# Gate and up products of the FFN: two moving halves side by side in one 512-column product per weight slice

### Which function is being tuned?

```python
h = rms_norm(x, norm_ffn[i])
x = x + swiglu(h, ffn_w_gate[i], ffn_w_up[i], ffn_w_down[i])      # layers 0 and 1
...
h = causal_depthwise_conv(rms_norm_2(x, g) @ w_up, dw_w, dw_b)    # layer 2
gate, up = h[..., :D_FF_2], h[..., D_FF_2:]
return (jax.nn.silu(gate) * up) @ w_down
```

### Which lines change?

`xh` and `xl` become the two halves of one tile `xhl`. In each step after a layer's first, a slice of the high weights multiplies both in one product of 512 columns, whose result fills a whole bank: left half for `xh`, right half for `xl`. The slice of the low weights times `xh` is added to the left half by a product of 256 columns. Gate and up each get a bank of their own, in two pairs of banks (4 and 5, 6 and 7) used in turn. DVE adds the two halves of each bank into `gs` and `us` (a reduction over a pair of elements 256 columns apart), and the tanh, the convolution and the gated product read these. Gate and up are signalled apart. The first step of a layer keeps its 256-column products, in the new banks. The loops of PE, ACT and DVE are unrolled by six instead of three, and PE waits for bank 7 (`mem_out`) ahead of each FFN.

```diff
--- before.py
+++ after.py
@@ -250,8 +250,8 @@
         wh = [sb(f"wh{s}", [P, 2048], F32R) for s in range(3)]
         wl = [sb(f"wl{s}", [P, 2048], F32R) for s in range(3)]
         xt = sb("x_tok", [P, NT, D])
-        xh = sb("xh", [P, KD, SEQ], F32R)
-        xl = sb("xl", [P, KD, SEQ], F32R)
+        xhl = sb("xhl", [P, 2, KD, SEQ], F32R)
+        xh, xl = xhl[:, 0, :, :], xhl[:, 1, :, :]
         mh = sb("mh", [P, KD, SEQ], F32R)
         ml = sb("ml", [P, KD, SEQ], F32R)
         km = sb("k_mem", [P, KD, SEQ])
@@ -309,6 +309,8 @@
         ga = at_("ga", [P, SEQ])
         cg = [at_(f"cg{s}", [P, SEQ]) for s in range(3)]
         cu = [at_(f"cu{s}", [P, SEQ]) for s in range(3)]
+        gs = at_("gs", [P, SEQ])
+        us = at_("us", [P, SEQ])

         XN = 9 * D * 4
         xn = at_("xn", [P, NT, D], off=XN)
...
@@ -602,23 +605,29 @@

                     s = (m0 + jj) % 3
                     n, m = n0 + j, m0 + j
+
+                    def conv_start(half, src, dst):
+                        c2 = C_DW + 2 * NF2 + half * STEPS
+                        cb = C_DW + 3 * NF2 + half * STEPS
+                        act.activation(dst[:, :], src[:, :], ACT.Identity, scale=col[:, bass.ds(j + c2, 1)],
+                                       bias=col[:, bass.ds(j + cb, 1)]).then_inc(conv_in, 1)
+
+                    act.wait_ge(gate_sum, m + 1)
+                    if layer < 2:
+                        act.activation(th[s][:, :], gs[:, :], ACT.Tanh, scale=0.5).then_inc(tanh_done, 1)
+                    else:
+                        conv_start(0, gs, cg[s])
+                        act.wait_ge(conv_tap, 4 * (j + 1) - 2)
+                        act.activation(th[s][:, :], cg[s][:, :], ACT.Tanh, scale=0.5).then_inc(tanh_done, 1)
+                        act.wait_ge(up_sum, m + 1)
+                        conv_start(1, us, cu[s])
                     act.wait_ge(block_used, n + 1)
-                    b = bank[4 + s]
-                    if layer < 2:
-                        act.activation(th[s][:, :], b[:, 0:SEQ], ACT.Tanh, scale=0.5).then_inc(tanh_done, 1)
-                    else:
-                        for half, dst in ((0, cg[s]), (1, cu[s])):
-                            c2 = C_DW + 2 * NF2 + half * STEPS
-                            cb = C_DW + 3 * NF2 + half * STEPS
-                            act.activation(dst[:, :], b[:, half * SEQ:(half + 1) * SEQ], ACT.Identity,
-                                           scale=col[:, bass.ds(j + c2, 1)],
-                                           bias=col[:, bass.ds(j + cb, 1)]).then_inc(conv_in, 1)

                     def next_weights():

                         if i is not None or jj + 3 < STEPS:
                             ns = (n0 + jj) % 3
-                            act.wait_ge(raw_full[ns], 32 * ((n0 + jj) // 3 + 2) + (0 if i is None else 32 * i))
+                            act.wait_ge(raw_full[ns], 32 * ((n0 + jj) // 3 + 2) + (0 if i is None else 64 * i))
                             act.activation(wh[ns][:, :], raw[ns][:, :], ACT.Copy).then_inc(hi_done, 1)
                         else:
                             hi(n0 + jj + 3)
...
@@ -640,14 +644,14 @@
                         next_weights()
                     if i is not None or jj + 2 < STEPS:
                         s2_ = (m0 + jj + 2) % 3
-                        q = 16 * ((m0 + jj + 2) // 3 + 1) + (0 if i is None else 16 * i)
+                        q = 16 * ((m0 + jj + 2) // 3 + 1) + (0 if i is None else 32 * i)
                         dhi(s2_, m + 2, q)

                 dhi(m0 % 3, m0, 16 * (m0 // 3 + 1))
                 step(0, None, 0)
-                with act.Fori(0, LOOPED // 3) as i:
-                    for s in range(1, 4):
-                        step(3 * i + s, i, s)
+                with act.Fori(0, LOOPED // 6) as i:
+                    for s in range(1, 7):
+                        step(6 * i + s, i, s)
                 for j in range(LOOPED + 1, STEPS):
                     step(j, None, j)

@@ -1034,19 +1038,33 @@
                 def step(j, i, jj):
                     s = (m0 + jj) % 3
                     n, m = n0 + j, m0 + j
-                    g, u = bank[4 + s][:, 0:SEQ], bank[4 + s][:, SEQ:2 * SEQ]
+                    pair = bank[4 + 2 * (jj % 2)], bank[5 + 2 * (jj % 2)]
+
+                    def taps(half, src, dst):
+                        dve.wait_ge(conv_in, 2 * j + half + 1)
+                        for back in (1, 2):
+                            if back == 2:
+                                dve.wait_ge(conv_tap, 4 * j + 2 * half + 1)
+                            c = C_DW + (2 - back) * NF2 + half * STEPS
+                            dve.scalar_tensor_tensor(
+                                out=dst[:, back:SEQ], in0=src[:, 0:SEQ - back],
+                                scalar=col[:, bass.ds(j + c, 1)], in1=dst[:, back:SEQ],
+                                op0=ALU.mult, op1=ALU.add).then_inc(conv_tap, 1)
+
+
+                    dve.wait_ge(gate_done, m + 1)
+                    dve.tensor_reduce(gs[:, :], pair[0][:, :].rearrange("p (a s) -> p s a", a=2), AX.X, ALU.add) \
+                       .then_inc(gate_sum, 1)
+                    dve.wait_ge(gate_sum, m + 1)
                     if layer == 2:
-
-                        dve.wait_ge(conv_in, 2 * j + 2)
-                        for half, (src, dst) in enumerate(((g, cg[s]), (u, cu[s]))):
-                            for back in (1, 2):
-                                if back == 2:
-                                    dve.wait_ge(conv_tap, 4 * j + 2 * half + 1)
-                                c = C_DW + (2 - back) * NF2 + half * STEPS
-                                dve.scalar_tensor_tensor(
-                                    out=dst[:, back:SEQ], in0=src[:, 0:SEQ - back],
-                                    scalar=col[:, bass.ds(j + c, 1)], in1=dst[:, back:SEQ],
-                                    op0=ALU.mult, op1=ALU.add).then_inc(conv_tap, 1)
+                        taps(0, gs, cg[s])
+                    dve.wait_ge(block_used, n + 1)
+                    dve.tensor_reduce(us[:, :], pair[1][:, :].rearrange("p (a s) -> p s a", a=2), AX.X, ALU.add) \
+                       .then_inc(up_sum, 1)
+                    dve.wait_ge(up_sum, m + 1)
+                    g, u = gs[:, :], us[:, :]
+                    if layer == 2:
+                        taps(1, us, cu[s])
                         dve.wait_ge(conv_tap, 4 * j + 4)
                         g, u = cg[s][:, :], cu[s][:, :]
                     dve.wait_ge(tanh_done, m + 1)
@@ -1074,9 +1092,9 @@
                     next_weights()

                 step(0, None, 0)
-                with dve.Fori(0, LOOPED // 3) as i:
-                    for s in range(1, 4):
-                        step(3 * i + s, i, s)
+                with dve.Fori(0, LOOPED // 6) as i:
+                    for s in range(1, 7):
+                        step(6 * i + s, i, s)
                 for j in range(LOOPED + 1, STEPS):
                     step(j, None, j)

...
@@ -1717,19 +1735,39 @@
                 n0, m0 = at[f"ffn{layer}"], STEPS * layer
                 if layer == 0:
                     pe.wait_ge(cols_done, 2)
+                pe.wait_ge(mem_out, (1, 4, 8)[layer])
+
+                def first_up():
+
+                    pe.wait_ge(lo_done, n0 + 1)
+                    for of_lo in (False, True):
+                        for k in range(KD):
+                            pe.wait_ge(t_lo if of_lo else t_hi, KD * e + k + 1)
+                            for half in range(2):
+                                o = bank[4 + half][:, of_lo * SEQ:(of_lo + 1) * SEQ]
+                                a = (2 * k + half) * P
+                                for w_ in ((wh,) if of_lo else (wh, wl)):
+                                    ins = pe.matmul(o, w_[n0 % 3][:, a:a + P], (xl if of_lo else xh)[:, k, :],
+                                                    start=not of_lo and k == 0 and w_ is wh, stop=True,
+                                                    skip_group_check=True)
+                                if of_lo and k == KD - 1:
+                                    ins.then_inc((gate_done, block_used)[half], 1)

                 def up(j, jj):
                     n, m = n0 + j, m0 + j
-                    ns, s = (n0 + jj) % 3, (m0 + jj) % 3
+                    ns = (n0 + jj) % 3
                     pe.wait_ge(lo_done, n + 1)

                     pe.wait_ge(prod_done, m + 1)
                     for half in range(2):
+                        b = bank[4 + 2 * (jj % 2) + half]
                         for k in range(KD):
                             a = (2 * k + half) * P
-                            ins = three(bank[4 + s][:, half * SEQ:(half + 1) * SEQ], wh[ns][:, a:a + P],
-                                        wl[ns][:, a:a + P], xh[:, k, :], xl[:, k, :], k == 0, k == KD - 1)
-                    ins.then_inc(block_used, 1)
```

(26 more changed lines are left out.)

### What does the profiler show before the change?

How to read it: one execution, slowest core, us unless ns; L and a number is a source line. 1 busy time by engine, 2 the same in 40 slices (tenths; PEclk the granted TensorE clock), 3 DMA queues, 4 the chain that set the end, 5 groups by cost and what they waited for, 6 DMA issues and landing times.

```text
span 977.6 us, 16715 instructions
## 1 busy us (share of the span) xinstructions
PE 932.3 (95%) x6380; PEld 849.3 (87%) x6380; DVE 538.5 (55%) x882; ACT 475.7 (49%) x767; POOL 337.6 (35%) x188
## 2 busy tenths in 40 slices
PE   3899999999999999999999999998999989999996
PEld 3899999999977799999999999586798789999995
DVE  3884444335454664443345486765564576666655
ACT  4753444434554464444334452467444465555542
POOL 1364433340000045333442369800100164444441
PEclk9999999999999999999999999688999999999999
DMA  9677666632431568666554665201343477566601
GB/s 303 197 233 219 193 193 185 184 116 80 157 120 45 173 201 251 193 185 182 180 183 131 174 156 185 86 2 44 129 173 86 147 207 211 179 182 193 193 22 43
DMA packets 187405, 154.33 MB, mean 158 GB/s; under 512 B 6573, under 2 KB 172685, under 8 KB 187357
## 3 DMA queue, kind: packets, MB, share of 16 engines
q1 hardware_dynamic: 184941, 148.67, 49.8%
q0 software_dynamic: 752, 2.39, 0.9%
q10 hardware_dynamic: 1664, 2.60, 0.8%
HBM read 152.04 MB, written 1.05 MB: 157 GB/s over the span
## 4 chain that ended last, share of the span: by engine, by line
PE 83%; DVE 6%; ACT 4%; issue 2%; POOL 2%; DMA 1%; ACTq 1%; SPq 0%; DVEq 0%
PE bank L1620 24%; PE bank L1622 24%; PE bank L1621 24%; DVE wl L964 2%; DMA raw<-in_pool_w 1%; PE bank L2038 1%; PE bank L1712 1%; PE bank L1637 1%; ACT wh L555 1%; PE bank L1932 1%; ACTq L826 1%; PE bank L1931 1%; PE bank L2176 1%; POOL st L1511 1%; PE bank L2077 1%
## 5 line engine op out<-in xcount | busy, mean ns | idle before, releaser
L1531 POOL TENSOR_TENSOR dl<-draw,dh 128x1024 fp32r<-128x1024 f32 x66 | 239.6, 3632 | 291.5 <-ACT dh L599 291.5
L1620 PE MATMUL bank<-xh,wh 128*128 128x256 f32 x1192 | 337.9, 284 | 1.3 <-DVE xl L1182 0.7
L1622 PE MATMUL bank<-xh,wl 128*128 128x256 f32 x1192 | 337.1, 283 | 0.0
L1621 PE MATMUL bank<-xl,wh 128*128 128x256 f32 x1192 | 337.1, 283 | 0.0
L1620 PEld LDWEIGHTS bank<-xh,wh 128*128 128x128 f32 x1192 | 227.5, 191 | 5.1 <-DVE wl L964 1.2
L1621 PEld LDWEIGHTS bank<-xl,wh 128*128 128x128 f32 x1192 | 227.5, 191 | 2.7
L1622 PEld LDWEIGHTS bank<-xh,wl 128*128 128x128 f32 x1192 | 227.9, 191 | 0.1
L964 DVE TENSOR_TENSOR wl<-raw,wh 128x2048 fp32r<-128x2048 f32 (+5 forms) x53 | 113.5, 2148 | 56.6 <-ACT wh L555 56.6
L1064 DVE TENSOR_TENSOR wl<-raw,wh 128x2048 fp32r<-128x2048 f32 x57 | 137.4, 2410 | 1.4 <-ACT wh L622 1.4
L622 ACT ACTIVATE wh<-raw 128x2048 fp32r<-128x2048 f32 x57 | 108.7, 1907 | 7.8 <-DMA raw<-in_ffn_w_up 7.7
L1620 PE MATMUL bank<-dh,hh 128*128 128x512 f32 x264 | 104.7, 397 | 3.5 <-DVE hl L1070 3.5
(11 more groups left out here) (297 smaller groups left out, 1440.6 us busy)
## 6 DMA issues: line engine op xcount, KB each, us to landing
raw<-in_ffn_w_up SPq DMA_DIRECT2D x88, 512.0 KB, 6.1
draw<-in_ffn_w_down SPq DMA_DIRECT2D x66, 512.0 KB, 3.5
raw<-in_ffn_w_gate SPq DMA_DIRECT2D x44, 512.0 KB, 5.3
raw<-in_w_in SPq DMA_DIRECT2D x18, 512.0 KB, 5.1
raw<-in_xattn_wk SPq DMA_DIRECT2D x8, 512.0 KB, 4.7
raw<-in_mla_w_o SPq DMA_DIRECT2D x8, 512.0 KB, 4.0
raw<-in_xattn_wv SPq DMA_DIRECT2D x8, 512.0 KB, 4.5
raw<-in_w_out SPq DMA_DIRECT2D x8, 512.0 KB, 4.6
```

What stands on the lines that cost most here:

```text
L1531: pool.tensor_tensor(dl[s][:, :], draw[s][:, :], dh[s][:, :].bitcast(F32), ALU.subtract) \
L1620: pe.matmul(outp, a_hi, b_hi, start=start, stop=False, **kw)
L1621: pe.matmul(outp, a_hi, b_lo, start=False, stop=False, **kw)
L1622: return pe.matmul(outp, a_lo, b_hi, start=False, stop=stop, **kw)
```

### How long did it take before?

| | before |
|---|---|
| time, median of 3 runs | 987.71 us (987.04 to 988.75) |
| profiled execution: its time / its span | 979.36 us / 977.6 us |
| PE busy | 932.3 us (95%), 6380 matmuls |
| PEld (weight loads, overlapping PE) | 849.3 us (87%) |
| DVE / ACT / POOL busy | 538.5 (55%) / 475.7 (49%) / 337.6 us (35%) |
| chain that ended last, by engine | PE 83%, DVE 6%, ACT 4% |

### What happened to the run time?

Slower: a run takes 3.3% more time than it did.

| | before | after |
|---|---|---|
| time, median | 988.23 us (4 runs) | 1020.05 us (4 runs, 1019.56 to 1023.36) |
| ratio after / before | | 1.0331, 95% interval 1.0293 to 1.037 |
| profiled execution: its time / its span | 979.36 / 977.6 us | 1020.01 / 1018.3 us |
| granted clock of the profiled execution | 0.978 | 0.967 |

The kernel became 31.8 us slower.

A forecast was written before the change was run, and what follows sets the result against it. TensorE was taken to bound the FFN steps, busy 172.79 of 173.00 us. Gate and up at 5.65 instead of 5.75 us, 0.1 us less in each of 63 steps, gain 6 us: 982 us forecast, range 979 to 987.

The forecast's parts named there:

- One 512-column product costs 0.233 to 0.234 us, so a step's gate and up take 5.65 us instead of 5.75.: FFN steps on TensorE: 16 products of 512 columns and 16 of 256 replace 48 of 256, 0.1 us less a step.
- the way to a slower kernel that was named: 512-column products, operand in two runs, result across the bank, stream worse: 0.25 us each, 0.17 us lost a step, 998 us.
- The up sum stays hidden behind products.: FFN steps: the up sum, at most 0.85 us on DVE, lengthens the way to `hl` but stays hidden.
- DVE has room for 1.7 us a step, so that 63 steps gain alike.: FFN steps: DVE, busy 79.93 of 173 us, has room for two sums of at most 0.85 us each per step.
- Layers 0 and 1 bring two thirds of 6 us.: FFN steps, each layer's first left as it is: 0.1 us less a step, 63 steps gaining 6 us together.

### Why was the prediction wrong?

The forecast was 982 us; the kernel took 1020.05 us, 3.3% over the time before.

The main cause: in layer 2, whose gate and up go through a convolution, the change made the serial round of DVE and ACT in each step (from one split of the next weights to the next) 9.83 us long, and that round, instead of TensorE, set the step, which had been 8.55 us. With the change undone in layer 2 alone the kernel took 983.36 us, against 985.20 before on the same chip; with the change kept in layer 2 alone it took 1017.50 us. With everything of the change in place and only DVE's weight split in layer 2 cut from 2048 to 512 columns, its round fell to 8.34 us, TensorE no longer stopped, and the kernel took 988.57 us.

- *One 512-column product costs 0.233 to 0.234 us, so a step's gate and up take 5.65 us instead of 5.75.* Right: in layer 0 they take 5.65 us, and the step 8.44 in place of 8.55 us. Two runs of the moving operand and a result over the whole bank cost nothing extra, so the way to a slower kernel that was named did not come about.
- *The up sum stays hidden behind products.* Right for the looped steps of layer 0, where the rows came from: a sum takes 0.69 us, `hl` (the low part of the gated product, which the down products need) ends 2.7 us after its step's products, and the product that needs it starts 8.4 us after them. It was wrong in layer 2, where PE waited 1.25 us for `hl` in each step.
- *DVE has room for 1.7 us a step, so that 63 steps gain alike.* This is the step that failed. The room was read in layer 0 (DVE busy for 79.93 of 173 us) and carried over to layer 2, which has four taps more on DVE (the multiply-and-adds of the convolution) and two operations more on ACT. There DVE was busy for 95.13 of 150 us before the change, and its slack was the 2.2 to 2.3 us in which it waited for ACT once a step. By their own time the sums, 1.36 us, would have fitted into that as well. What was left out is that they split one wait into several. Before, ACT began the convolution straight from the bank, for both halves, while DVE idled. Now DVE must sum, wait 0.93 us for ACT, tap, sum, wait 0.92 us, tap. With a first tap of 1.00 us in place of 0.48, that makes 3.7 us where 2.29 were free. Over the round DVE was still idle for 27% of the time, so its busy share would not have shown this either.
- *Layers 0 and 1 bring two thirds of 6 us.* About right on the whole. From the first `hl` of a layer to its last, these two layers together took 348.9 us before and 343.4 to 347.1 us in the six profiled executions that had the change in them, 1.9 to 5.6 us less, 4.4 in the mean. The sum had nothing for the start of layer 0, where PE now waits for `hl`: its first four steps took 31.8 to 33.6 us in place of 31.1. The time of the kernel is too coarse for this: with the change in these layers alone it took 983.36 us against 985.20.

The longer first tap has a cause of its own: two things together. Its source moved from the bank to `gs` in SBUF, so that it reads two tensors in SBUF, and GpSimd was at work at the time (DVE comes to the tap just before GpSimd is done with the low part of the down weights). Either alone costs nothing: from the bank the tap took 0.47 us beside GpSimd in the kernel before, and with GpSimd's operation cut to a quarter of its columns, so that it was done earlier, the tap from SBUF took 0.48 us and the round 9.32 us. The rest of what the round is longer than the old step, 0.8 of 1.28 us, is due to the sums and the split waits. The Trainium skill, in "GPSIMD Engine Reference", section "8. Key points", says that GpSimd shares its SBUF interfaces with VectorE and contends with instructions that have two SBUF inputs or run in a two-port mode. The trace agrees for the tap, with its two SBUF inputs: 1.00 us beside GpSimd and 0.48 us without it. In a run in which DVE made the convolution's scale and bias from a single SBUF source, that operation took 1.61 us beside GpSimd and 0.41 without it; no run here shows whether it ran in a two-port mode.

### What carries over to other kernels?

A change that acts in several stages is to be costed in each of them, in the one with the most work on the helping engines first. For an engine off the critical path, its busy share is not its room: lay out its own program for one step with every wait for another engine, and compare the length of that round with the step of the engine that bounds. An operation put between the producer and two consumers costs its own time and also makes their waits serial; and a source that moves from a bank to SBUF can bring the operation into contention with GpSimd.

### What was not expected of the hardware?

- The same kernel's time moves with the clock that TensorE is granted. Nineteen executions of the kernel before on one chip took 977.08 to 991.20 us, the quickest at a mean granted clock of 0.980, the slowest at 0.966. In the profiles of before and after the difference lies in the attention stage, where PE waits often: from layer 1's last `hl` to layer 2's first 258.6 us before and 270.1 after, at a granted clock of 0.85 and 0.76 between 600 and 700 us. Layers 0 and 1 do not bring it: with the change in them alone ten executions took 975.25 to 994.07 us, the quickest at a mean granted clock of 0.984, and the profiled one spent 267.4 us in that stretch; with the change in layer 2 alone it was 266.9 us. Whether a few microseconds there follow the whole change stays open: with it and the shortened split none of ten executions was under 987.07 us, and the profiled one spent 271.6 us in that stretch.
- The contention goes both ways, and in these rows the operation that started first kept its time. GpSimd's 1024 columns took 3.89 us where DVE's weight split of 2.28 us had started ahead of them, and 2.39 us in the run in which that split was cut to 512 columns (first line). A quarter of the columns, 256, still took 2.23 us beside the whole split (second line, of the run in which GpSimd makes 256 columns and ACT starts the convolution), and ended 0.6 us after it. Where GpSimd had started first, at the start of layer 0 in the kernel after, the same split took 3.95 us.

```profile
...
864.81 2.39 POOL L1550 TENSOR_TENSOR dl<-draw,dh 128x1024 fp32r<-128x1024 f32 x1 [5.95 <-ACT dh L602]
...
```

```profile
...
863.69 2.23 POOL L1549 TENSOR_TENSOR dl<-draw,dh 128x256 fp32r<-128x256 f32 x1 [7.08 <-ACT dh L602]
...
```

- The changed step of layers 0 and 1 took either 8.45 or 8.34 us, and each value held throughout a layer's looped steps. In the kernel after it was 8.45 in layers 0 and 1; with the change undone in layer 2 alone it was 8.45 in layer 0 and 8.34 in layer 1; with the shortened split alone it was the other way round. The runs don't explain it. The 5.65 us that met the forecast for gate and up belong to the longer one.
